# Expert rows weighted at the bank and added into x by accumulating gathers

**Trace summary.** How to read it: one execution, slowest core, us unless ns; L and a number is a source line. 1 busy time by engine, 2 the same in 40 slices (tenths; PEclk the granted TensorE clock), 3 DMA queues, 4 the chain that set the end, 5 groups by cost and what they waited for, 6 DMA issues and landing times.

```text
span 1967.2 us, 25331 instructions
## 1 busy us (share of the span) xinstructions
PE 1901.2 (97%) x9070; PEld 1256.1 (64%) x9070; DVE 1134.8 (58%) x2175; ACT 477.4 (24%) x1048; POOL 398.4 (20%) x310
## 2 busy tenths in 40 slices
PE   9999999999999999999699999999999999999993
PEld 5655658756665546888465556586566655468882
DVE  4788732644787866111657886436458788641126
ACT  3133313343220011111132333132432300111112
POOL 1322233122220012000324222421222200210013
PEclk9999999999999999999899999999999999999997
DMA  4555677422328406999832112122223392179996
GB/s 179 204 203 203 224 276 269 183 92 86 124 94 325 151 36 224 407 400 369 326 108 113 75 75 76 43 86 81 86 86 118 127 352 86 71 284 425 377 372 236
DMA packets 77916, 376.33 MB, mean 191 GB/s; under 512 B 6705, under 2 KB 15281, under 8 KB 64578
## 3 DMA queue, kind: packets, MB, share of 16 engines
q1 hardware_dynamic: 43154, 260.35, 34.3%
q10 hardware_dynamic: 26000, 82.90, 10.9%
q0 software_dynamic: 8640, 31.46, 4.2%
HBM read 262.44 MB, written 113.30 MB: 191 GB/s over the span
## 4 chain that ended last, share of the span: by engine, by line
PE 90%; DVE 5%; DMA 3%; ACT 1%; issue 1%; POOL 1%; ACTq 0%; DVEq 0%; SPq 0%; POOLq 0%
PE bank L1038 41%; PE bank L2183 9%; PE bank L2042 8%; PE bank L2067 6%; PE bank L2218 4%; PE bank L1051 3%; PE bank L1064 2%; PE bank L1091 2%; PE bank L1129 2%; PE bank L750 2%; PE bank L1103 1%; PE bank L1228 1%; PE bank L733 1%; PE bank L2175 1%; PE bank L2192 1%
## 5 line engine op out<-in xcount | busy, mean ns | idle before, releaser
L1038 PE MATMUL bank<-x,ring 128*128 128x384 f32 x1056 | 359.4, 489 | 2.3 <-issue 2.3
L1038 PE MATMUL bank<-hT,ring 128*128 128x384 f32 x1056 | 359.1, 489 | 0.1
L1038 PEld LDWEIGHTS bank<-x,ring 128*128 128x128 f32 x1056 | 195.4, 190 | 135.7 <-issue 12.7
L1038 PEld LDWEIGHTS bank<-hT,ring 128*128 128x128 f32 x1056 | 195.7, 190 | 134.6 <-issue 11.3
L1533 DVE SCALAR_TENSOR_TENSOR reg_a<-cvx,pp,reg_a 128x783 f32<-128x783 f32 x120 | 142.6, 1189 | 4.3
L1292 ACT ACTIVATE sums<-bank 128x384 f32<-128x384 f32 x132 | 64.9, 491 | 242.8 <-PE bank L1038 237.3
L2581 DVE SCALAR_TENSOR_TENSOR prob<-prob,bank 128x256 f32<-128x256 f32 x30 | 12.6, 421 | 178.7 <-ACT prob L2298 178.7
L1476 DVE SCALAR_TENSOR_TENSOR gbuf<-bank,sums 128x384 f32<-128x384 f32 x96 | 53.5, 557 | 85.8 <-PE bank L1038 77.6
L1813 POOL TENSOR_TENSOR ring<-dg,ring 128x512 f32<-128x512 f32 x24 | 34.0, 1416 | 257.0 <-PE bank L1038 257.0
L2266 ACT ACTIVATE prob<-x 128x1024 f32<-128x1024 f32 x12 | 12.7, 1058 | 291.7 <-DVE x L2431 291.7
L2042 PE MATMUL bank<-oT,reg_a 128*128 128x384 f32 x256 | 82.9, 486 | 0.0
(11 more groups left out here) (389 smaller groups left out, 3285.3 us busy)
## 6 DMA issues: line engine op xcount, KB each, us to landing
ring<-in_wd SPq DMA_DIRECT2D x26, 2048.0 KB, 9.3
blocks<-hT SPq DMA_DIRECT2D x16, 3072.0 KB, 22.4
gate_dram<-gbuf ACTq DMA_DIRECT2D x64, 384.0 KB, 2.3
ring<-gate_dram SPq DMA_DIRECT2D x16, 1536.0 KB, 7.4
ring<-in_we SPq DMA_DIRECT2D x8, 2048.0 KB, 14.7
hT<-blocks ACTq DMA_DIRECT2D x26, 512.0 KB, 9.5
wide<-in_we SPq DMA_DIRECT2D x6, 2048.0 KB, 23.9
oT<-in_we SPq DMA_DIRECT2D x6, 2048.0 KB, 21.9
```

What stands on the lines that cost most here:

```text
L1038: mm = nc.tensor.matmul(bank[i % 2][:, 0:HALF], w[:, k, :], a[:, k, :], start=(k == 0 and r in (0, 1, 3)), stop=(k == 3), skip_group_check ...
```

**Old kernel.**

| | before |
|---|---|
| time, median of 3 | 1967.38 us (1967.2 to 1969.23) |
| profiled execution: time and span | 1967.2 us |
| TensorE busy | 1901.2 us, 97% |
| VectorE busy | 1134.8 us, 58% |
| ScalarE busy | 477.4 us, 24% |
| GpSimd busy | 398.4 us, 20% |
| packets of the software DMA queue | 8640, 31.46 MB, 4.2% of 16 engines' span |

**Task.**

```python
for l in range(DEPTH):
    h = rms_norm(x, norm_mix_g[l])
    x = x + hybrid_mixer(h, ...)
    h = rms_norm(x, norm_ffn_g[l])
    x = x + hierarchical_moe(h, ...)
return rms_norm(x, final_norm_g)

# hierarchical_moe: top-1 group of 4, top-2 of its 4 experts
top_w = softmax(top_val) * g_gate
hid = silu(h @ w1[e]) * (h @ w3[e]) * combine[e]
out = sum_e hid @ w2[e]
```

**Change tried.** Each row's weight is now scattered into slot_weight, a column in DRAM with one place per row of the blocks (12 transfers of 128 single numbers a layer; eight of them stand in GpSimd's order ahead of the fifth tile's rstd). Before a block leaves the banks, its 128 weights are loaded (row_w), and ScalarE and VectorE multiply by them as they evict. The rows that come back are already weighted: twelve early gathers and six late ones a layer add straight into x in the DMA. An early gather goes to a row of zeros where the token's row is with a late expert. A gather on a tile waits for the one before it on that tile. The sums on VectorE, the gather buffers and the waits on them are gone. The weights of the first four tiles are worked out in a batch ahead of the last two. The core of the diff:

```diff
--- before.py
+++ after.py
@@ -614,41 +617,32 @@
         w_top = [rt[:, 144 + T * c:144 + T * (c + 1)] for c in range(TOP)]
-        w_late = rt[:, 320:320 + T]
         flat_of = lambda a: a.rearrange("p a b -> p (a b)")
-        back_place = [(ring[:, 0, 2 * D:3 * D], ring[:, 0, 3 * D:4 * D]), (flat_of(cvx[:, :, :])[:, 0:D], flat_of(gbuf[:, :, :])[:, 0:D]),
-                      (flat_of(dg[:, :, :]), reg_a[:, D:2 * D]), (wide[:, 0:D], wide[:, D:2 * D]),
-                      (wide[:, 2 * D:3 * D], wide[:, 3 * D:4 * D])]
-        back_place += [back_place[1]]
-
-        def y_late(t):
-            return reg_b[:, t * D:(t + 1) * D]
-
-        def gather(pool, layer, t):
-            if t >= 3:
-                pool.wait_ge(combined, TOP * (T * layer + t - 2))
-            for c in range(TOP):
-                i = TOP * t + c
-                pool.indirect_dma_start(
-                    out=back_place[t][c], out_offset=None, in_=blocks,
-                    in_offset=bass.IndirectOffsetOnAxis(ap=slots[:, i:i + 1], axis=0)).then_inc(gathered[t], 16)
-
-        def combine(dve, layer, t):
-            dve.wait_ge(gathered[t], 16 * ((TOP + 1) * layer + TOP))
-            for c in range(TOP):
-                stt(x[:, t, :], back_place[t][c], w_top[c][:, t:t + 1], x[:, t, :], ALU.mult, ALU.add
-                    ).then_inc(combined, 1)
-                dve.wait_ge(combined, TOP * (T * layer + t) + c + 1)
+        GATHERS = TOP + 1
+        def gather(pool, layer, t, c):
+            if layer or c:
+                pool.wait_ge(gathered[t], 16 * (GATHERS * layer + c))
+            i = TOP * t + c
+            pool.indirect_dma_start(
+                out=x[:, t, :], out_offset=None, in_=all_rows,
+                in_offset=bass.IndirectOffsetOnAxis(ap=early_slots[:, i:i + 1], axis=0),
+                compute_op=ALU.add).then_inc(gathered[t], 16)
         def gather_late(pool, layer, t):
             if t == 0:
                 pool.wait_ge(late_out, 16 * LATE * layer)
-                pool.wait_ge(combined, TOP * T * layer)
+            pool.wait_ge(gathered[t], 16 * (GATHERS * layer - 1))
             pool.indirect_dma_start(
-                out=y_late(t), out_offset=None, in_=late_dram,
-                in_offset=bass.IndirectOffsetOnAxis(ap=late_slots[:, t:t + 1], axis=0)
-                ).then_inc(gathered[t], 16)
+                out=x[:, t, :], out_offset=None, in_=late_dram,
+                in_offset=bass.IndirectOffsetOnAxis(ap=late_slots[:, t:t + 1], axis=0),
+                compute_op=ALU.add).then_inc(gathered[t], 16)
+        def x_complete(eng, layer, t):
+            eng.wait_ge(gathered[t], 16 * GATHERS * layer)
         def load_params(sp, layer):
             sp.dma_start(gain, gain_in[layer:layer + 1, :].to_broadcast([P, D])).then_inc(gain_row_in, 16)
...
@@ -847,10 +841,6 @@
         def head_vector(dve, layer):
             done = Tally(dve, v_head)
-            def add_late(t):
-                dve.wait_ge(gathered[t], 16 * (TOP + 1) * layer)
-                done(stt(x[:, t, :], y_late(t), w_late[:, t:t + 1], x[:, t, :], ALU.mult, ALU.add), x_new)
-
             def variance(t):
...
@@ -901,31 +891,18 @@
             def norm(t):
                 variance(t)
                 scale(t)
-                if layer and t + 2 < T:
-                    add_late(t + 2)
             if layer == L:
-                for t in range(3):
-                    if t == 2:
-                        variance(0)
-                    add_late(t)
+                variance(0)
                 for t in range(T):
                     if t + 1 < T:
                         variance(t + 1)
                     scale(t)
-                    if t + 3 < T:
-                        add_late(t + 3)
                 return
             if layer:
                 for n in range(4):
                     weights_sum(n)
-                add_late(0)
-                variance(0)
-                scale(0)
-                add_late(1)
-                add_late(2)
-            else:
-                norm(0)
+            norm(0)
             norm(1)
             norm(2)
             if layer == 0:
...
@@ -2019,6 +2003,8 @@
                     sp.dma_start(down_slot[t_last], mine[:, UW:EW]).then_inc(more_in, 16)
                     sp.wait_ge(xt_mm, LOOP - 1)
                     sp.dma_start(x_in[s_last], block_rows[bass.ds(row, 1)].rearrange("a p d -> (a p) d")
+                                 ).then_inc(more_in, 16)
+                    sp.dma_start(row_w[:, LOOP:LOOP + 1], weight_rows[bass.ds(row, 1)].rearrange("a p o -> (a p) o")
                                  ).then_inc(more_in, 16)
                     sp.wait_ge(more_y, i * 2 + 2)
                     sp.dma_start(block_rows[bass.ds(row, 1)].rearrange("a p d -> (a p) d"), y_sb[s_last]
...
@@ -2287,6 +2291,9 @@
                 def load_rows(b):
                     act.dma_start(rows_at(b), block_rows[PER_EXPERT * ORDER[b]]).then_inc(block_in[b % 2], 16)
+                def load_weights(b):
+                    act.dma_start(row_w[:, b:b + 1], weight_rows[PER_EXPERT * ORDER[b]]).then_inc(row_w_in, 16)
                 def turn_in(b):
                     act.wait_ge(xt_mm, pos(b) + 1)
                     if b > 0 and b + 2 < NE and b + 2 != LOOP:
@@ -2301,7 +2308,10 @@
                     s = b % 2
                     act.wait_ge(down_mm, pos(b) + 1)
                     y_free(act, b)
-                    activate(y_sb[s][:, 512:1024], y_bank(b)[1][:, :], ACT.Copy).then_inc(y_ev_act, 1)
+                    weight_loaded(act, b)
+                    activate(y_sb[s][:, 512:1024], y_bank(b)[1][:, :], ACT.Copy, scale=row_w[:, b:b + 1]).then_inc(y_ev_act, 1)
+                    if b + 1 < NE:
+                        load_weights(b + 1 if b + 1 != LOOP else LOOP + 1)
                     act.wait_ge(y_ev, pos(b) + 1)
                     act.wait_ge(y_ev_act, pos(b) + 1)
                     if b < LOOP:
@@ -2318,6 +2328,8 @@
                 trips = act.value_load(table_e[0:1, SPARE + 1:SPARE + 2], min_val=1, max_val=SPARE + 1)
                 gate_hid(0)
                 turn_in(1)
+                act.wait_ge(weights_out, 16 * TOP * T * (layer + 1))
+                load_weights(0)
                 rows_out(0)
                 turn_in(2)
                 gate_hid(1)
...
@@ -2353,7 +2366,7 @@
                         turn_in(b + 2)
                     rows_out(b)
                     if b == LOOP + 2 and layer + 1 < L:
-                        act.wait_ge(combined, TOP * (T * layer + 1))
+                        act.wait_ge(down_mm, pos(LOOP + 1) + 1)
                         act.dma_start(ring[:, 0, :], wd[(layer + 1) * CHUNKS]).then_inc(head_in[0], 16)
             def tail_gpsimd(pool):
@@ -2365,29 +2378,43 @@
                     for c in range(TOP):
                         i = TOP * t + c
                         pool.indirect_dma_start(
-                            out=blocks, out_offset=bass.IndirectOffsetOnAxis(ap=slots[:, i:i + 1], axis=0),
+                            out=all_rows, out_offset=bass.IndirectOffsetOnAxis(ap=slots[:, i:i + 1], axis=0),
                             in_=h_rows[t], in_offset=None).then_inc(scattered_first if n < FROM_BLOCKS else scattered, 16)
+                def scatter_weights(n):
+                    t = tile_order[n]
+                    pool.wait_ge(slots_done, n + 1)
+                    for c in range(TOP):
+                        i = TOP * t + c
+                        pool.indirect_dma_start(
+                            out=slot_weight, out_offset=bass.IndirectOffsetOnAxis(ap=slots[:, i:i + 1], axis=0),
+                            in_=w_top[c][:, t:t + 1], in_offset=None).then_inc(weights_out, 16)
                 pool.wait_ge(rows_init, 16 * NE)
-                pool.wait_ge(zeros_out, 16 * (layer + 2))
+                pool.wait_ge(zeros_out, 16 * (layer + 4))
                 for n, t in enumerate(tile_order):
+                    if n == T - 2:
+                        pool.wait_ge(weight_steps, 3)
+                        for m in range(n):
+                            scatter_weights(m)
                     pool.wait_ge(var_done, n + 1)
                     nc.gpsimd.tensor_tensor(rstd[:, t:t + 1], msq[:, 8 + t:9 + t], nhalf[:, 0:1], ALU.pow
                                             ).then_inc(rs_done, 1)
                     if n:
                         scatter(n - 1)
                 scatter(T - 1)
+                pool.wait_ge(weight_steps, 6)
+                for n in range(T - 2, T):
+                    scatter_weights(n)
                 pool.wait_ge(table_done, 2)
                 for s in range(2):
                     pool.wait_ge(y_out[s], 16 * ((LOOP + 1 - s) // 2))
                 pool.wait_ge(loop_over, 1)
-                for t in range(T):
-                    if t == 2:
-                        pool.wait_ge(xt_mm, pos(LOOP + 2) + 1)
-                    if t == 3:
```

(118 more changed lines are left out.)

**Outcome.** Run time went up by 3.5%.

| | before | after |
|---|---|---|
| time, median | 1967.29 us (1966.54 to 1969.23) | 2036.7 us (2034.32 to 2039.85) |
| ratio | | 1.0349, 95% interval 1.0337 to 1.0362 |
| span of the profiled execution | 1967.2 us | 2033.4 us |
| TensorE busy | 1901.2 us | 1918.2 us |
| VectorE busy | 1134.8 us | 1093.6 us |

The kernel became 69 us slower. VectorE lost 41 us of work. TensorE's instructions are the same in number, but they were busy for 17 us longer, at a mean granted clock of 0.973 of full speed against 0.988; the other 49 us by which the profiled span grew are time in which TensorE stood idle. Layer 0 and layer 1 lose about the same. The table follows layer 0: the first up product of the spare loop, and the first transposition of the next layer's head, by the chains of waits.

A forecast was written before the change was run, and what follows sets the result against it. The prediction took each layer's end to be set by store, late gather, sum and norm. With 9 us off for sums, 5 on for scatters and 7 on for accumulating gathers, it gave 1970 us, range 1957 to 1992.

The forecast's parts named there:

- a block's weight load lands within an expert's period: Weight loads before each block's eviction: they should land within an expert's period; no time was added for them.
- The scatters of weights, eight of which stand in GpSimd's order ahead of the fifth tile's rstd: On GpSimd: 8 to 10 us of issuing, of which 2 to 3 us per layer reach the routing chain, 5 us.
- adding in the DMA doubles a gather's engine time: Software queue: reading x as well doubles 1.4 us a transfer, so twelve early gathers need 33 us instead of 17.
- 7 us lost for the gathers: Accumulating gathers beside weight loads and stores, late six slower too: 3 to 4 us lost per layer, 7 us in all.
- 9 us won by the sums' leaving: Ends of both layers and norms: VectorE's late sums and waits on them go, together about 9 us off.
- the 39 us up to the late gathers: Layer 0, spare-block loop: from first early gather at 931.28 to first late one at 970.15, cover for twelve early gathers.
- the first late sum of layer 0: End of layer 0, on the chain store, late gather, sum, norm: its leaving saves 1.28 us.
- the sums held back the late gather of layer 0: End of layer 0: the late gather waits about 1 us for VectorE's sums, which the change saves.
- the last eviction of layer 1: End of layer 1: two sums of 1.2 and 1.3 us hold back a late expert's eviction; part of 5 us won.
- the later sums between the norms: Late sums among the norms: perhaps 2 us won in layer 0; in layer 1 five of six, within 5 us won.

**Why the prediction was wrong.**

The kernel takes 2036.7 us, not 1970, and 1992 was the upper bound. The main cause is that evictions wait for weights loaded from DRAM, which the prediction put at nothing. Adding the parts one after another gives the whole loss of 69 us: 16.4 us for the accumulating gathers, 16.6 for the scatters of weights on top of them, and 36.3 for the loads of weights on top of both.

**The step that failed: that a block's weight load lands within an expert's period, and so costs nothing.** With the loads alone left out of the changed kernel (a fixed number in place of the weights) it took 2000.4 us, so the loads cost 36.3 of the 69 us. A load is issued when one block is evicted and is needed when the next one is. In the steady stretch that is 11.45 us. The loads took 9.8 us in the median and 13.7 at most; a few came after their eviction was due, but TensorE lost nothing there: its lag behind the kernel before, 16.0 us, stays the same from block to block. But the period isn't the same everywhere. The chain of waits of before, ahead of the spare loop:

```profile
892.39 7.14 PE bank L2183 x64
899.53 3.44 PE bank L2218 x8
902.97 0.88 PE bank L2175 x8
903.84 3.45 PE bank L2218 x8
...
909.23 7.41 PE bank L2192 x64
```

The down products of the two blocks ahead of the loop start 4.3 us apart (899.53 and 903.84), and those of the last two blocks follow one another (3.44 us each). The first block has no block ahead of it: its load stands in ScalarE's order behind the handling of the second block's rows, went at 798.43 and took 13.5 us. At just these places evictions wait for weights in the changed kernel: in layer 0 ScalarE stands idle for 12.57 us at the first block, 3.26 and 4.81 ahead of the loop, and 9.27 at the last block. With the loads issued three blocks ahead it took 2011.9 us: 24.8 us come back, and only the first block's wait stays. What stays, against no loads at all, is 11.5 us. The spacing was to be read from the chain of before; the prediction took one expert's period for all.

Why the loads are slow: they move 512 bytes, and the fastest took 2.0 us. The loads behind these four waits came behind row loads or stores of 512 KB in ScalarE's queue and beside the experts' weights or the gathers, and took 8.4 to 13.5 us while the DMA engines' busy share was 0.98 to 1.03. A load of 2.0 us, issued at 896.98, fell into a stretch at 0.27. That it is this company that makes them slow fits these numbers; which of it, the runs don't tell apart. The Trainium skill, "DMA: Bandwidth & Descriptors", section "Anatomy of one DMA — SWDGE (gpsimd) path", puts about 2.0 us of fixed time and bytes over 436 GB/s on a DMA that GpSimd issues. These loads are issued by ScalarE, so it is a near case only: the fastest load took as long, the median of 9.8 us lies far above it, and the measurement decides.

**The scatters of weights, eight of which stand in GpSimd's order ahead of the fifth tile's rstd, were sized at 2 to 3 us a layer, 5 us in all, and measured 16.6 us**: 2000.4 us with accumulating gathers, scatters and no loads, against 1983.8 us with neither scatters nor loads. For the first step the size was right: TensorE's idle time before the fifth tile grew by 2.4 us. What was not in the sum is what follows: after 3.30 us of idle time the granted clock falls, to 0.64 in the mean of one stretch, so that 32 products take 5.94 us and not 3.66, and the last row scatter and with it the second block's rows come later still. In the traces this makes 6.8 us in layer 0 and 13.0 us in all; the rest of the 16.6 us is not traced.

**The accumulating gathers: the mechanism was right, the size was off.** The prediction estimated that adding in the DMA doubles a gather's engine time, and that came out: with the accumulating gathers alone the software queue's packets took 127 us, against 83 before. If a row scatter still costs 1.4 us, that is 2.6 us a gather against 1.4, a factor of 1.9, by estimate. With plain gathers and the weights' way kept, the queue took 84 us, so the rise belongs to the accumulating. The Trainium skill, "Collectives: The Full Stack", section "The bandwidth ceiling: the fold count and why AG ≠ RS ≠ AR", says of collectives that a reducing transfer is slow not for the addition but because it reads two sources. It measures 1.93 between the two kinds, and the estimate here is close; that the second read is the reason here, no run shows. The prediction took 7 us lost for the gathers and 9 us won by the sums' leaving, 2 us won on balance. With the accumulating gathers and no weights scattered or loaded the kernel took 1983.8 us: 16.4 us lost on balance. The early gathers were to be done within the 39 us up to the late gathers. The first was issued at 929.96, and the last, issued at 957.75, landed at 980.8, 51 us after it. So they stand in the way of the last late store, which took 10.06 us to land and 3.2 before; the first late gather went from 5.50 to 7.56 us in layer 0. Of the 9 us to be won, little stood on the path: the first late sum of layer 0 went, 1.3 us, but the sums held back the late gather of layer 0 by 0.2 us and not 1 (the last store landed at 969.2, the last sum ended at 969.4), and the last eviction of layer 1 by 0.2 us (VectorE's half began at 1936.61, ScalarE's at 1936.40). What the later sums between the norms were worth, no run separates.

**The parts don't stand apart.** With plain gathers and VectorE's sums put back, and only the weights' way through DRAM kept, the kernel lost 45.6 us; with the accumulating gathers and no weights 16.4 us, together 62.0. Both cost 69. Most of the 7 us more are at the late blocks of layer 0. There TensorE stood idle up to the next layer for 27.1 us with both, for 14.3 with the weights' way alone, for 22.2 with the gathers alone and for 15.5 before: the last block's weights took 9.8 us to land with accumulating gathers in the queues, and 3.2 us with plain ones, where the last two blocks ran without a wait.

**What to carry to other kernels.**

A small operand that makes a round trip through DRAM can cost the landing time of its load under the traffic of that stretch (here 2.0 to 13.7 us for 512 bytes), so it is to be issued that much ahead of the closest pair of its users, not of their mean distance. Work that is put into an in-order engine ahead of a small step of the critical chain is to be priced with what follows from the idle time, the clock among it. An addition moved into a DMA took nearly twice the engine time of the plain transfer here, by estimate, and where the queues were already full that landed on the store that came next.

**What the runs showed of the hardware that was not expected.**

GpSimd takes longer to issue an accumulating gather: 1.54 us, where a plain one took 0.95 us, for the same 128 rows of 4 KB. The early ones landed 18.2 us after their issue in the median, and the plain ones 9.9 us. A scatter of 128 single numbers took 0.97 us to issue, about as long as a plain gather of 128 rows of 4 KB.

A multiplication by a number per row at the eviction of 128x512 took VectorE 0.75 us instead of 0.69 for the copy, and ScalarE 0.69 instead of 0.60. A multiplication by one fixed number took 0.69 and 0.60, as the copy did.
